# An RWKV chunk stage on TensorE: 64x64 tiles moved from the two diagonal quadrants to all four, with the sum of P on TensorE

### Which function is being tuned?

```python
def rwkv7_recurrence(r, w, k, v, kk, a, S0):
    def step(S, xs):
        rt, wt, kt, vt, kkt, at = xs
        sa = jnp.einsum('bhvk,bhk->bhv', S, -kkt)
        S = S * wt[:, :, None, :] + sa[..., None] * (kkt * at)[:, :, None, :] + vt[..., None] * kt[:, :, None, :]
        return S, jnp.einsum('bhvk,bhk->bhv', S, rt)
```

### What does the change do?

Each head pair's products are laid out so that the operand rows of one half write either column half: `QUADS` lists the four combinations of a row half and a column half in the order in which TensorE gets them. The heads of a pair therefore change halves at some products, and two layouts alternate (by pair p, or by slot s). The two row halves write different PSUM banks. In the levels X, its transpose and P become separate matmuls of 64 columns, and the sum of P is accumulated in PSUM by an additional matmul with the identity, so that one copy per group and level brings all three back: VectorE copies for q = 0, ScalarE for q = 1. The gates take two pairs in one instruction. The first term of the right-hand side (`seq_r0`) and the state's term of the output are issued ahead of the products that need the newest data. The sampled step has 4 levels instead of 3, and its states are made in four parts instead of two. The S5 products that fill gaps use other banks.

```diff
...
-        TOP = [5 if c < NCR else 2 for c in ORDER]
+        TOP = [5 if c < NCR else 3 for c in ORDER]
...
+                R = (slice(0, 64), slice(64, P))
+                QUADS = ((0, 0), (1, 1), (0, 1), (1, 0))
+
+                def scores(i, q):
                     c = ORDER[i]
                     cols = slice(LR * c, LR * c + LR)
...
+                    if q:
+                        pe.wait_ge(S("rk_g"), 2 * i + 1)
+                    elif i:
+                        pe.wait_ge(S("rk_tokc"), 2 * i)
...
+                    for e in range(3):
+                        for h, b in QUADS:
+                            p, out = 2 * q + b, PP[2][R[b], h, 128 * e:128 * e + (128 if e < 2 else 64)]
+                            if e < 2:
+                                mm(out, BK[R[h], p, e, cols], AR[R[h], p, :, cols])
+                            else:
+                                last = mm(out, AR[R[h], p, 0, cols], BK[R[h], p, 0, cols])
+                    last.then_inc(S("rk_sc"), 1)
...
+                def tokens(i, q):
...
+                    if q:
+                        pe.wait_ge(S("rk_tokc"), 2 * i + 1)
+                    else:
+                        pe.wait_ge(S("rk_g"), 2 * i + 2)
+                    for k in range(3):
+                        for h, b in QUADS:
+                            p = 2 * q + b
+                            src = BK[R[h], p, k, cols] if k < 2 else zr[R[h], 8 + p, cols]
+                            last = mm(PP[2][R[b], h, 320 + 64 * k:384 + 64 * k], src, ident[R[h], R[h]])
+                    last.then_inc(S("rk_tok"), 1)
 
                 def level(i, k):
+
                     top, g = TOP[i], i % 2
                     for q in range(2):
                         if k == 0:
-                            pe.wait_ge(S("rk_g"), 4 * i + 2 * q + 2)
+                            pe.wait_ge(S("rk_g"), 2 * i + q + 1)
                         if LB[i] + k:
-                            pe.wait_ge(S(f"rk_lc{q}"), LB[i] + k)
-                        for pp in range(2):
-                            p = 2 * q + pp
-                            b = PP[1][:, q, 192 * pp:192 * pp + 192]
-                            for r in rows2():
-                                if k == 0:
-                                    mm(b[r, 0:64], Gs[r, g, p, 256:320], Gs[r, g, p, 0:64])
-                                    last = mm(b[r, 128:192], Gs[r, g, p, 0:64], Gs[r, g, p, 256:320])
-                                    continue
-                                v = XPA[r, q, k % 2, pp, :, :]
-                                if k < top - 1:
-                                    mm(b[r, 0:128], v[:, 2, :], v[:, 0:2, :])
-                                else:
-                                    last = mm(b[r, 64:128], v[:, 2, :], v[:, 1, :])
-                                if k < top:
-                                    last = mm(b[r, 128:192], v[:, 0, :], v[:, 2, :])
-                        last.then_inc(S(f"rk_lv{q}"), 1)
+                            pe.wait_ge(S("rk_lx" if q else "rk_lc"), LB[i] + k)
+
+                        def out(w, s, e):
+                            return PP[q][R[s], w, 64 * e:64 * e + 64]
+
+                        if k == 0:
+                            x, xt = (lambda w, s, c0=c0: Gs[R[w], g, 2 * q + s, c0:c0 + 64] for c0 in (0, 256))
+                        else:
+                            x, pr, xt = (lambda w, s, e=e: XPA[R[w], q, k % 2, s, e, :] for e in range(3))
+                        if k < top - 1:
+                            for w, s in QUADS:
+                                mm(out(w, s, 0), xt(w, s), x(w, s))
+                        if k < top:
+                            for w, s in QUADS:
+                                mm(out(w, s, 2), x(w, s), xt(w, s))
+                        for w, s in QUADS:
+                            i_ = ident[R[w], R[w]]
+                            mm(out(w, s, 1), i_, pr(w, s) if k else i_, True, False)
+                        for w, s in QUADS:
+                            last = mm(out(w, s, 1), xt(w, s), pr(w, s) if k else ident[R[w], R[w]], False, True)
+                        last.then_inc(S("rk_lv"), 1)
...
+                def seq_r1(i):
+                    c, g = ORDER[i], i % 2
+                    pe.wait_ge(S("rk_tokc"), 2 * i + 2)
+                    pe.wait_ge(S("rk_r0"), i + 1)
+                    for q in range(2):
+                        for h, b in QUADS:
+                            last = mm(PP[3][R[b], h, 64 * q:64 * q + 64], Gs[R[b], g, 2 * q + h, 128:192],
+                                      tok[R[b], g, 2 * q + h, 2, :], False, q == 1)
                     last.then_inc(S("rk_r1"), 1)
 
...
+                def sample_states(u):
+
+                    g, q, b = AT_S % 2, u // 2, u % 2
                     pe.wait_ge(S("e_samples"), 2 + q)
-                    if q:
-                        pe.wait_ge(S("rs_sc"), q)
-                    for pp in range(2):
-                        p = 2 * q + pp
-                        for k in range(2):
-                            for h in range(2):
-                                for a in range(2):
-                                    r, w = slice(64 * h, 64 * h + 64), slice(64 * h + 32 * a, 64 * h + 32 * a + 32)
-                                    last = mm(PP[0][r, a, 256 * pp:256 * pp + 256], tok[w, g, p, k, :],
-                                              UVm[w, k, p, :, :].rearrange("p j n -> p (j n)"), k == 0, k == 1)
+                    if u:
+                        pe.wait_ge(S("rs_sc"), u)
+                    else:
+                        pe.wait_ge(S("rk_yc"), AT_S + 1)
+                    for k in range(2):
+                        for h in range(2):
+                            for a in range(2):
+                                w = slice(64 * b + 32 * a, 64 * b + 32 * a + 32)
+                                last = mm(PP[3][R[h], a, 0:256], tok[w, g, 2 * q + h, k, :],
+                                          UVm[w, k, 2 * q + h, :, :].rearrange("p j n -> p (j n)"), k == 0, k == 1)
                     last.then_inc(S("rs_s"), 1)
...
                 for i in range(NCR + 1):
-                    after = i < NCR
+                    after, sampled = i < NCR, i == AT_S + 1
+                    if i:
+                        seq_r0(i - 1)
                     level(i, 0)
+                    if i == 1:
+                        pe.wait_ge(S("rw_gatec"), 4)
...
+                    if after:
+                        scores(i + 1, 0)
+                    else:
+                        s5_transpose(4)
+                    level(i, 3)
+                    if after:
+                        scores(i + 1, 1)
+                    else:
+                        s5_transpose(5)
+                    if sampled:
+                        sample_states(0)
                     if TOP[i] == 5:
-                        for k in (3, 4, 5):
-                            level(i, k)
-                            if not after:
-                                s5_transpose(k + 1)
-                            if i == AT_S + 1:
-                                if k < 5:
-                                    sample_states(k - 3)
-                            elif after and k < 5:
-                                scores(i + 1, (2 * k - 6, 2 * k - 5))
+                        level(i, 4)
+                    if sampled:
+                        sample_states(1)
+                    elif after:
+                        tokens(i + 1, 0)
+                    if TOP[i] == 5:
+                        level(i, 5)
+                    if sampled:
+                        sample_states(2)
+                        sample_states(3)
+                        tokens(i + 1, 0)
                     if after:
-                        if TOP[i] != 5 or i == AT_S + 1:
-                            scores(i + 1, range(RP))
-                        tokens(i + 1)
-                for q in range(2):
-                    pe.wait_ge(S(f"rk_lc{q}"), LB[NCR + 1])
+                        tokens(i + 1, 1)
+                    else:
+                        s5_transpose(6)
+                seq_r0(NCR)
...
+            def level(i, k):
+
+                top = TOP[i]
+                b = PP[1][:, :, 0:192].rearrange("p a (e n) -> p a e n", e=3)
+                e = slice(0 if k < top - 1 else 1, 3 if k < top else 2)
+                dst = XPA[:, 1, (k + 1) % 2, :, e, :] if k < top else PF[:, i % 2, 2:4, :].unsqueeze(2)
+                act.wait_ge(S("rk_lv"), 2 * (LB[i] + k) + 2)
+                A(dst, b[:, :, e, :], ACT.Copy).then_inc(S("rk_lx"), 1)
+
...
-                def gate(i, ps):
+                def gate(i, q):
 
                     if i >= 2:
                         dve.wait_ge(S("rk_y"), i - 1)
                     m = c_("rk" if ORDER[i] < NCR else "rk_s", 320)
-                    for p in ps:
-                        dve.wait_ge(S("rk_sc"), 4 * i + p + 1)
```

(256 more changed lines are left out.)

67 lines of the change are left out of this document (23 added, 44 removed).

### What did one profiled run look like?

How to read it: one execution, slowest core, us unless ns; L and a number is a source line. 1 busy time by engine, 2 the same in 40 slices (tenths; PEclk the granted TensorE clock), 3 DMA queues, 4 the chain that set the end, 5 groups by cost and what they waited for, 6 DMA issues and landing times. The chain is left out here.

```text
span 1753.3 us, 35253 instructions
## 1 busy us (share of the span) xinstructions
PE 1628.0 (93%) x14910; PEld 1569.6 (90%) x14910; DVE 1041.1 (59%) x1431; ACT 477.5 (27%) x691; POOL 876.0 (50%) x731
## 2 busy tenths in 40 slices
PE   6999997588997999999989998989999999998996
PEld 5999996487986999999989998977799999998996
DVE  4813786756646777776632239776776777664012
ACT  4102324510133343333310031131414333332001
POOL 3645568189105644444376756700374444445763
PEclk8989998698998999999989999998999999999998
DMA  4211221110126222222223221273322222222222
GB/s 177 80 53 61 67 70 54 51 73 2 57 42 239 90 84 84 84 84 84 72 67 88 76 80 60 72 211 128 104 94 81 84 84 84 84 84 65 78 83 89
DMA packets 50684, 149.18 MB, mean 85 GB/s; under 512 B 17552, under 2 KB 19232, under 8 KB 48416
## 3 DMA queue, kind: packets, MB, share of 16 engines
q1 hardware_dynamic: 50592, 147.91, 26.5%
HBM read 127.58 MB, written 19.13 MB: 84 GB/s over the span
## 5 line engine op out<-in xcount | busy, mean ns | idle before, releaser
L286 PE MATMUL PP<-arena_r,dual_r 128*128 128x256 f32 (+2 forms) x6428 | 1117.1, 298 | 46.8 <-DVE hT_r L276 16.2
L286 PEld LDWEIGHTS PP<-arena_r,dual_r 128*128 128x128 f32 (+1 forms) x6428 | 966.7, 191 | 51.6 <-issue 24.2
L286 PE MATMUL PP<-hT_r,dual_r 128*128 128x320 f32 (+2 forms) x2176 | 646.9, 297 | 0.0
L273 POOL TENSOR_TENSOR dual_r<-w_ring,dual_r 128x1024 fp32r<-128x1024 f32 (+1 forms) x198 | 485.4, 2452 | 22.9 <-ACT dual_r L1995 4.6
L273 POOL TENSOR_TENSOR dual_r<-w_ring,cst 128x1024 fp32r<-128x1024 f32 (+1 forms) x114 | 216.6, 1900 | 416.1 <-PE PP L286 271.8
L286 PEld LDWEIGHTS PP<-hT_r,dual_r 128*128 128x128 f32 (+1 forms) x2176 | 412.1, 189 | 1.4
L276 DVE SCALAR_TENSOR_TENSOR rowbuf<-rowbuf,convp 128x592 f32<-128x592 f32 x176 | 271.6, 1543 | 96.6 <-ACT rowbuf L2018 95.9
L286 PE MATMUL PP<-arena 64*64 64x64 f32 (+9 forms) x3608 | 201.8, 256 | 32.2 <-DVE arena L273 14.0
L286 PEld LDWEIGHTS PP<-arena 64*64 64x64 f32 (+3 forms) x3608 | 177.6, 147 | 53.4 <-issue 28.8
L1995 ACT ACTIVATE dual_r<-w_ring 128x1024 fp32r<-128x1024 f32 x84 | 89.2, 1062 | 328.1 <-PE PP L286 328.1
L273 DVE TENSOR_TENSOR xT<-PP,xT 128x576 f32<-128x576 f32 x32 | 24.2, 758 | 257.4 <-PE PP L286 257.4
(11 more groups left out here) (282 smaller groups left out, 1369.2 us busy)
## 6 DMA issues: line engine op xcount, KB each, us to landing
w_ring<-in_w SPq DMA_DIRECT2D x150, 512.0 KB, 3.5
w_ring<-in_w_down SPq DMA_DIRECT2D x32, 448.0 KB, 3.3
w_ring<-in_w_down SPq DMA_DIRECT2D x16, 512.0 KB, 3.6
xT<-in_x SPq DMA_DIRECT2D x8, 576.0 KB, 7.0
gy_scratch<-dual SPq DMA_DIRECT2D x1, 2304.0 KB, 9.0
dual<-gy_scratch SPq DMA_DIRECT2D x1, 2304.0 KB, 14.1
out_y<-hT SPq DMA_DIRECT2D x4, 576.0 KB
xT<-in_C SPq DMA_DIRECT2D x1, 2064.0 KB, 8.5
```

The costliest lines, as they stand in the source:

```text
L273: return eng.tensor_tensor(out, a, b, op)
L286: return nc.tensor.matmul(out, lhsT, rhs, start=start, stop=stop)
```

### How long did it take before?

| | before |
|---|---|
| median of 3 runs, us | 1753.39 (1749.95 to 1755.8) |
| the profiled execution, us | 1755.08 (span 1753.3) |
| granted TensorE clock, mean | 0.951 of 2.4 GHz |
| busy of the span: TensorE matmul, weight load, VectorE, ScalarE, GpSimd | 93%, 90%, 59%, 27%, 50% |
| the stage of the change, from the first scores to the last step | about 343 to 522 us of the span |

### What was expected?

TensorE, nearly always busy, was taken as the bound: 14.0 us of records plus 0.4 us waiting per chunk saves 5.6 us over 8 chunks, the sampled step 4 us, 9 to 10 us in all: 1744 us, range 1711 to 1764.

### What happened to the run time?

New time over old: 1.0030, so close to no change.

| | before | after |
|---|---|---|
| median of 18 runs each, us | 1753.31 | 1758.72 (1753.17 to 1765.96) |
| ratio to before, 95% interval | | 1.0030 (1.0019 to 1.0042) |
| the profiled execution, us (span) | 1755.08 (1753.3) | 1753.17 (1751.2) |

The change made the kernel 5 us slower.

What follows compares the result with a forecast made beforehand.

Steps and rivals of the forecast that it cites:

- 4 us saved in the step of the sampled rows: Sampled step: VectorE has less to do ahead of the states, which waited 2.5 us for it; estimated 4 us saved.
- Waiting of 0.4 us a chunk: Chunk steps: fuller interleaving and copies split between VectorE and ScalarE cut TensorE's waiting from about 1.4 to 0.4 us.
- The array at 25 ns a record: TensorE in a chunk: loads into one row half queue whatever the column half, so 560 records take 14.0 us.
- two stretches before the change: Profile before: 16 columns per load gave 48 ns per row half; column halves sharing all rows, 48 per 64-column load.
- A chunk of 14.4 us: Each of 8 chunk steps: 14.0 us of array plus 0.4 us waiting, 0.7 us less each, 5.6 us in all.
- The faster case that was named: Chunk steps: quadrants overlap, copies and waits set about 10.5 us a chunk, time near 1713 us; faster overall given 0.55.
- The slow case that was named: Chunk steps: a record keeps 28 ns, a chunk needs 15.8 us plus waits, about 1763 us; slower overall given 0.28.
- The chunk before: Baseline for the chunk steps: 15.1 us from one second half of the tokens to the next, about 1.4 us waiting.

### Why was the prediction wrong?

The forecast was 1744 us, 9 to 10 us faster: each of the eight chunk steps down from 15.1 to 14.4 us (14.0 us of the array and 0.4 us of waiting), and 4 us saved in the step of the sampled rows. Measured were 5 us more than before.

The main cause of the outcome: TensorE ran short of instructions. The change doubled the array's pace and raised the matmuls of a chunk from 200 to 280, and after it TensorE got 64 matmuls (128 matmul records and 128 loads) per 3.7 us and stood idle ahead of nearly every such block, mostly for 0.3 to 1.7 us, with nothing in the profile that it waited for ("issue"). 280 / 64 x 3.7 us = 16.2 us a chunk, against 15.7 us before. Dividing the time of five chunk steps by their records gives, per 128 records, 3.77 and 3.65 us in two executions of the changed kernel, 3.80 us with 24 matmuls of a chunk saved by merging X and P, 3.92 us with the 48 identity matmuls left out: about the same whatever is computed, and 3.68 us in the last if the 4.4 us are taken off in which TensorE waited for VectorE and ScalarE. The kernel before has 4.91 us and no such wait, and the changed kernel with its products put back into their own column halves 4.16 us with one; there the array is the slower of the two.

What is shown and what is inferred: the constant count, the packet of the instruction queue 2.2 to 2.9 us before the end of every such wait, the wait that grew to 5.0 us where a large write had delayed the packet to 7.7 us after the one before, the disappearance of the waits when the same instructions run slower, and the time that falls with the number of matmuls (17 us for the 48, about 5 us for the 24) are measured. That the wait is for that packet is inferred from this, since the profile names nothing; why the matmuls start only 2.2 to 2.9 us after it, and why the packets come no faster, is not shown. The Trainium skill ("Runtime: NRT & Kernel Launch", Instruction fetch mechanics) states that instructions are refilled in blocks of 256 and that the cost of crossing a block is mostly hidden. The count agrees, 128 loads and 128 matmuls; hidden it is not here.

Point by point:

- Waiting of 0.4 us a chunk: this is the step that cost the forecast. In five chunk steps TensorE waited 24.2 and 22.4 us in the two executions, 4.5 to 4.8 us a chunk, all but 0.8 us of it "issue". The sum had no term for the supply of instructions.
- The array at 25 ns a record, because weight loads into one row half would queue whatever the column half: this step failed too, the other way. In a burst the records come every 14 to 15 ns, about 28 ns per row half, below the 48 ns that had been read off two stretches before the change, and TensorE is busy 11.7 to 11.9 us a chunk instead of 14.0. Of the two stretches, the 16-column products load the same quadrant again and again, so they say nothing of two column halves. Why full-row products that alternate the column halves went at 48 ns per load no run here explains.
- A chunk of 14.4 us: failed with these, at 16.3 to 16.8 us. The faster case that was named, overlapping quadrants and about 10.5 us set by copies and waits for them, had the right array and the wrong limit; VectorE and ScalarE were waited for under 1 us in five steps. The slow case that was named, 28 ns a record and 1763 us, came near in time (81 to 84 us over 2850 records is 29 ns) by another cause, which is luck.
- The chunk before was taken as 15.1 us from one interval; the mean of five is 15.7 us, with 0.7 us of waiting.
- 4 us saved in the step of the sampled rows: not seen. It took 37.7 and, with a later write cut up, 33.6 us before, and 33.0 and 41.9 us in two executions after. TensorE's waits for VectorE there add up to 7.0 and 9.0 us against 5.8 before. The longest, 4.3 and 4.5 us, is for the second half of the masked copies of the sampled rows, from which the new states are made, and VectorE makes it only after two sums of states; and in the slower execution the granted clock is 1.2 GHz in most of the step.
- What lies around the stage was not in the sum. The projection behind it starts 19.1 us after the start of the last block of normalisation before, 22.2 and 20.7 us in the two executions after. In the first TensorE waits 14.2 instead of 11.1 us, and GpSimd, which prepares the weights, waits for their transfer until 533.2 us, hardly earlier than before (534.3 us), though the stage ended 4 us earlier. In the second the wait is 11.1 us as before, and the block takes 9.7 instead of 8.0 us at a mean clock of 0.82.

The two traced executions add up in this way against the traced one of before (us):

| | first | second |
|---|---|---|
| up to the step of the sampled rows | -4.49 | -0.01 |
| that step | -4.75 | +4.15 |
| five chunk steps | +5.60 | +3.00 |
| to the last block of normalisation | -0.32 | -0.32 |
| from it to the projection | +3.17 | +1.69 |
| the rest of the span | -1.31 | -0.71 |
| span | -2.10 | +7.80 |

Only the five chunk steps are longer in every trace: 83.9, 81.3 and, with the write cut up, 82.4 us against 78.3 and, with it cut up, 79.0 us before, 3.9 us on the means. The other large rows change from one execution to the next (2.5 of the 4.49 us lie ahead of the stage, and the sampled step differs by 4 us between two executions of the kernel before too), so how much of the median's 5 us each is, these traces cannot settle.

What the overlap of the quadrants was worth by itself is known: the changed kernel without it is at 1.0112 of the time before, with it at 1.0030, a gain of 14 us, where 28 ns saved on each of 280 matmuls in 8 chunks would be about 63 us. The other parts of the change together cost more than it gave, about 20 us (1.0112); most of the 80 extra matmuls are the 48 with the identity and the 24 that separate X from P, and without them the kernel took 17 and 5 us less. The four quadrants with the 200 matmuls of before were not run.

### What carries over to other kernels?

Packing small matmuls into more quadrants pays until the instructions run short: count matmuls per microsecond beside columns, and look for "issue" waits at a constant number of records. From there a matmul that does little, such as an identity that only adds a term, is no longer cheap: leaving them out, 48 in each of 8 chunks and 32 in the sampled step, saved 17 us, 41 ns apiece, where the array needs 28 and the supply 58 (3.7 us for 64). Merging 24 of a chunk's matmuls into wider ones gained about 5 us, beside 14 us for all the overlap.

### What did the runs show of the hardware?

Four 64 x 64 fp32 tiles do run side by side: 14 to 15 ns a record against 28 ns with two. The Trainium skill ("TensorE: Matmul & The Clock Gate", Wait — 56ns, not 53.3ns?) puts a floor of about 25 ns under the start-to-start time of matmuls however few their columns are; across four quadrants the trace goes below it, and the measurement decides. The sustained supply was about 34 matmul records per us (2850 in 83.88 us), with as many weight loads, and each wait for it ended 2.2 to 2.9 us after a packet of the instruction queue.
